# All eight products of the first weight group inside the input norm, norm parameters spread by TensorE, another order on VectorE

## The diff under test

Products 4 to 7 of the first pair move from the retention stage into the norm stage, so that 24 products are left to be spread over the steps of retention; ZR, where the products are kept, grows from 6 to 10 tiles. The four chunks of the second pair's weights are loaded and split in the norm stage too, at tiles 4 to 7. The two norm parameters no longer come by a transfer that repeats them on all 128 partitions: one row of each is loaded by ScalarE's queue, TensorE spreads it over the partitions by a matmul with a column of the identity, and ScalarE copies it to LNP. The sample rows are normed last and not fifth. On VectorE the order within a tile becomes statistics of the next tile, low half of the tile before, shift of this tile, gain of the next; the splits of the first pair's weights stand at tiles 1 and 2. On TensorE half a product stands between each two groups of transposes from the start, the first half product ahead of the second tile's transposes. In the retention stage the splits for pair 2 stand at steps 0, 1, 1 and 2 of pair 1, for pair 3 at steps 1 to 4 of pair 2. The diff is cut to its core: load order and wait counts of the later splits are left out.

```diff
@@ -147,7 +147,7 @@
         GQ = sb(tables, "R_GQ", [P, HP, P])
         KDEC = sb(tables, "R_KDEC", [P, HW])
         GCH = sb(tables, "R_GCH", [P, HP])
-        AHEAD, RING = 4, 6
+        AHEAD, RING = NT, NT + 2
         ZR = sb(tables, "R_ZR", [P, RING, 512])
         with ExitStack() as st:
             XN = sb(st, "XN", [P, 2, D])
...
@@ -156,9 +156,10 @@
             MV = sb(st, "MV", [P, 2, 2])
             VE = sb(st, "VE", [P, 2])
             RSTD = sb(st, "RSTD", [P, 2])
-            (g_in, const_in, stats_done, aggr_done, var_ready, rstd_ready, gained, scaled,
+            LNR = STG[:2, 0].rearrange("p k n -> p (k n)")
+            (row_in, const_in, spread_done, ln_ready, stats_done, aggr_done, var_ready, rstd_ready, gained, scaled,
              h_ready, turned, hi_ready, lo_ready, wlo, whi, tab_in, eps_ready, rows_zero, z_ready, copied) = sems(
-                "g_in const_in stats_done aggr_done var_ready rstd_ready gained scaled "
+                "row_in const_in spread_done ln_ready stats_done aggr_done var_ready rstd_ready gained scaled "
                     "h_ready turned hi_ready lo_ready wlo whi tab_in eps_ready rows_zero z_ready copied")
             CRAW = sb(st, "CRAW", [P, 4, P])
             SRAW = sb(st, "SRAW", [P, 2 * NB, P])
...
@@ -167,7 +168,7 @@
             w_in_s = sems("w_in_s0 w_in_s1 w_in_s2 w_in_s3")
             STG4 = sb(st, "STG4", [P, 4, 2, 512])
 
-            order = [*range(NT // 2), NT, *range(NT // 2, NT)]
+            order = [*range(NT), NT]
 
             def rows(i):
                 return P if order[i] < NT else NB
...
@@ -184,36 +185,30 @@
                             sp.wait_ge(rows_zero, BASE + 1)
                             sp.dma_start(HRES[:NB, NT], x_sample[:, 0, :]).then_inc(x_in[NT], 16)
 
-                    def load_ln(j, v, sem):
-                        sp.dma_start(LNP[:, j], v.rearrange("(a n) -> a n", a=1).broadcast_to([P, D])).then_inc(sem, 16)
-
-                    def load_w(c):
+                    def load_w(c, pair):
                         for k in range(2):
                             sp.dma_start(STG4[:, c, k].rearrange("p (j n) -> p j n", j=4),
-                                         w_in_v[:, 2 * c + k, 0:4, 0, :]).then_inc(w_in_s[c], 16)
+                                         w_in_v[:, 2 * c + k, 0:4, pair, :]).then_inc(w_in_s[c], 16)
 
                     load_x(0)
-                    load_ln(0, ln_in_g, g_in)
                     load_x(1)
-                    load_ln(1, ln_in_b, const_in)
-                    sp.dma_start(IDENT[:], c_ident).then_inc(const_in, 16)
+                    load_w(0, 0)
                     load_x(2)
-                    load_w(0)
+                    load_w(1, 0)
                     load_x(3)
-                    load_w(1)
-                    load_x(NT)
-                    load_w(2)
-                    load_x(4)
-                    load_w(3)
-                    load_x(5)
-                    load_x(6)
-                    load_x(7)
+                    load_w(2, 0)
+                    load_w(3, 0)
+                    for t in range(4, NT + 1):
+                        load_x(t)
                     sp.dma_start(SUMS[:], c_sum).then_inc(tab_in, 16)
                     sp.dma_start(CRAW[:2 * NCH, 0:3], conv_w.rearrange("a j (c f) -> c (a j) f", f=P)).then_inc(par_in, 16)
                     sp.dma_start(CRAW[:2 * NCH, 3], conv_b.rearrange("a (c f) -> (a c) f", f=P)).then_inc(par_in, 16)
                     sp.dma_start(SRAW[:2 * NCH], state_conv.rearrange("a b j (c f) -> c (a b j) f", f=P)).then_inc(par_in, 16)
                     for dst, src in ((ROPE, c_rope_ret), (DEC, c_decay), (GQ, c_gq), (KDEC, c_kdec), (GCH, c_gchunk)):
                         sp.dma_start(dst[:], src).then_inc(tab_in, 16)
+                    for c in range(4):
+                        sp.wait_ge(wlo, BASE + c + 1)
+                        load_w(c, 1)
                     sp.wait_ge(tab_in, BASE + 96)
                     clear_before(sp)
 
...
@@ -245,7 +240,7 @@
                     def shift(i):
                         t, u, n = order[i], i % 2, rows(i)
                         if i == 0:
-                            dve.wait_ge(const_in, BASE + 32)
+                            dve.wait_ge(ln_ready, BASE + 2)
                         dve.wait_ge(scaled, BASE + i + 1)
                         nc.vector.tensor_tensor(HRES[:n, t], XN[:n, u], LNP[:n, 1], ALU.add).then_inc(h_ready, 1)
 
...
@@ -256,26 +251,31 @@
                             HT[:, 1, :, ds(t * P, n)], PS[:, 2 * u:2 * u + 2].rearrange("p b (k n) -> p (b k) n", k=4)[:, :, :n],
                             S_ACT, HT[:, 0, :, ds(t * P, n)], ALU.mult, ALU.subtract).then_inc(lo_ready, 1)
 
-                    def split(c):
-                        dve.wait_ge(whi, BASE + c + 1)
-                        nc.vector.scalar_tensor_tensor(WS[:, 0, 1, 2 * c:2 * c + 2], STG4[:, c], S_W,
-                                                       WS[:, 0, 0, 2 * c:2 * c + 2], ALU.mult, ALU.subtract).then_inc(wlo, 1)
+                    def split(c, pair):
+                        dve.wait_ge(whi, BASE + 4 * pair + c + 1)
+                        nc.vector.scalar_tensor_tensor(WS[:, pair, 1, 2 * c:2 * c + 2], STG4[:, c], S_W,
+                                                       WS[:, pair, 0, 2 * c:2 * c + 2], ALU.mult, ALU.subtract).then_inc(wlo, 1)
 
                     stats(0)
-                    dve.wait_ge(g_in, BASE + 16)
+                    dve.wait_ge(ln_ready, BASE + 1)
+                    gain(0)
                     for i in range(NT + 1):
                         if i < NT:
                             stats(i + 1)
-                        gain(i)
+                        if i == 1:
+                            split(0, 0)
                         if i:
-                            shift(i - 1)
-                        if i >= 2:
-                            low(i - 2)
-                        if i in (2, 3):
-                            split(2 * i - 4)
-                            split(2 * i - 3)
-                    shift(NT)
-                    low(NT - 1)
+                            low(i - 1)
+                        shift(i)
+                        if i < NT:
+                            gain(i + 1)
+                        if i == 1:
+                            split(1, 0)
+                        if i == 2:
+                            split(2, 0)
+                            split(3, 0)
+                        if NT // 2 <= i < NT:
+                            split(i - NT // 2, 1)
                     low(NT)
                     dve.wait_ge(lo_ready, BASE + NT + 1)
                     nc.vector.tensor_copy(HTS[:].rearrange("p k a n -> p a k n"), HT[:, :, :, SEQ:])
...
@@ -313,12 +313,8 @@
                         if KD - 1 in ks:
                             mm.then_inc(z_ready, 1)
 
-                    low_half, high_half = range(0, KD // 2), range(KD // 2, KD)
-                    pieces = {2: ((0, low_half),), 3: ((0, high_half),), 4: ((1, low_half),), 5: ((1, high_half),),
-                              6: ((2, low_half),), 7: ((2, high_half),), 8: ((3, range(KD)),)}
-                    pe.wait_ge(const_in, BASE + 32)
-                    for i, t in enumerate(order):
-                        u, n = i % 2, rows(i)
+                    def turn(i):
+                        t, u, n = order[i], i % 2, rows(i)
                         pe.wait_ge(h_ready, BASE + i + 1)
                         if i >= 2:
                             pe.wait_ge(lo_ready, BASE + i - 1)
...
@@ -326,15 +322,38 @@
                             last = nc.tensor.transpose(PS[:, 2 * u + k // 4, (k % 4) * P:(k % 4) * P + n],
                                                        HRES[:n, t, k * P:(k + 1) * P], IDENT[:n, :n])
                         last.then_inc(turned, 1)
-                        if i == NT // 2 + 1:
-                            pe.wait_ge(par_in, BASE + 48)
-                            for j in range(4 + 2 * NB):
-                                src = CRAW[:2 * NCH, j] if j < 4 else SRAW[:2 * NCH, j - 4]
-                                mm = nc.tensor.transpose(PS[:, 4 + j // 10, (j % 10) * 2 * NCH:(j % 10 + 1) * 2 * NCH],
-                                                         src, IDENT[:2 * NCH, :2 * NCH])
-                            mm.then_inc(par_turned, 1)
-                        for m, ks in pieces.get(i, ()):
-                            project(m, ks)
+
+                    def turn_params():
+                        pe.wait_ge(par_in, BASE + 48)
+                        for j in range(4 + 2 * NB):
+                            src = CRAW[:2 * NCH, j] if j < 4 else SRAW[:2 * NCH, j - 4]
+                            mm = nc.tensor.transpose(PS[:, 4 + j // 10, (j % 10) * 2 * NCH:(j % 10 + 1) * 2 * NCH],
+                                                     src, IDENT[:2 * NCH, :2 * NCH])
```

(95 more changed lines are left out.)

## The program it belongs to

```
h = layer_norm(x, ln_in_g, ln_in_b)          # 1024 prompt rows and 8 sample rows, width 1024
z = h @ w_in                                 # 1024 x 3584: retention q, k, v, gate | attention q, k, v
q_r, k_r, v_r, g_r, q_a, k_a, v_a = split(z)
m = concat(swish(g_r) * head_norm(retention(q_r, k_r, v_r)), dilated_attention(q_a, k_a, v_a)) @ w_out
# then a norm, a convolutional feed-forward with a gate, and a last norm
```

## The kernel as it stood

| | us |
|---|---|
| median of 3 runs (lowest, highest) | 1443.62 (1442.38, 1444.29) |
| profiled execution, its own time | 1443.22 |
| span of the profiled execution | 1441.3 |
| TensorE (PE) busy | 1350.0 (94%) |
| VectorE (DVE) busy | 948.8 (66%) |
| ScalarE (ACT) busy | 555.9 (39%) |

### Its profile

How to read it: one execution, slowest core, us unless ns; L and a number is a source line. 1 busy time by engine, 2 the same in 40 slices (tenths; PEclk the granted TensorE clock), 3 DMA queues, 4 the chain that set the end, 5 groups by cost and what they waited for, 6 DMA issues and landing times. The chain is left out here.

```text
span 1441.3 us, 21969 instructions
## 1 busy us (share of the span) xinstructions
PE 1350.0 (94%) x8208; PEld 670.5 (47%) x8208; DVE 948.8 (66%) x1802; ACT 555.9 (39%) x894; POOL 410.3 (28%) x416
## 2 busy tenths in 40 slices
PE   3899999989999889799999999999999999999995
PEld 2455555545555444344444444444444444444442
DVE  8666776747756757576746885168851688516767
ACT  4332332246756731042224553045520455204522
POOL 2111010134343305023423442014420144202227
PEclk9999999999999989899999999999999999999998
DMA  7111111038667768530003321022210222102103
GB/s 256 30 31 45 36 39 35 13 103 168 122 132 160 151 154 254 184 130 8 9 0 108 88 75 43 1 73 75 78 40 0 76 72 79 38 0 81 52 0 124
DMA packets 183735, 114.05 MB, mean 79 GB/s; under 512 B 83551, under 2 KB 168495, under 8 KB 183367
## 3 DMA queue, kind: packets, MB, share of 16 engines
q1 hardware_dynamic: 183631, 112.65, 29.1%
HBM read 83.77 MB, written 10.15 MB: 65 GB/s over the span
## 5 line engine op out<-in xcount | busy, mean ns | idle before, releaser
L1935 PE MATMUL PS<-all_MT,all_WS 128*128 128x512 f16 x1056 | 238.9, 379 | 0.9 <-ACT ffn_UC L2154 0.8
L1993 PE MATMUL PS<-ffn_WD,ffn_HG 128*128 128x512 f16 x1032 | 223.9, 379 | 0.0
L1935 PE MATMUL PS<-all_HT,all_WS 128*128 128x512 f16 x792 | 183.6, 382 | 5.9 <-PEq L1501 2.8
L1935 PEld LDWEIGHTS PS<-all_MT,all_WS 128*128 128x128 f16 x1056 | 103.2, 99 | 121.1 <-ACT ffn_UC L2142 1.5
L1993 PEld LDWEIGHTS PS<-ffn_WD,ffn_HG 128*128 128x128 f16 x1032 | 100.8, 98 | 122.4 <-issue 1.3
L522 PE MATMUL PS<-all_WS,all_HT 128*128 128x512 f16 x672 | 150.9, 379 | 2.8 <-PEq L175 1.8
L2256 DVE SCALAR_TENSOR_TENSOR ffn_C<-ffn_UC,all_CWS,ffn_C 128x511 f32<-128x511 f32 (+1 forms) x132 | 136.8, 1037 | 23.7 <-ACT ffn_C L2123 19.3
L923 PE MATMUL PS<-all_WS,all_HT 128*128 128x384 f16 x744 | 127.9, 329 | 2.9 <-PEq L476 2.9
L2212 POOL TENSOR_TENSOR ffn_HG<-ffn_C,ffn_HG 128x1032 f16<-128x1032 f32 x22 | 62.3, 2831 | 239.2 <-ACT ffn_HG L2097 239.2
L1935 PEld LDWEIGHTS PS<-all_HT,all_WS 128*128 128x128 f16 x792 | 75.8, 98 | 100.4 <-ACT ffn_UC L2158 7.0
L2328 DVE SCALAR_TENSOR_TENSOR all_HRES<-PS,all_HRES 128x1024 f32<-128x1024 f32 x24 | 29.4, 1225 | 126.0 <-PE PS L1993 125.8
(11 more groups left out here) (276 smaller groups left out, 2185.8 us busy)
## 6 DMA issues: line engine op xcount, KB each, us to landing
all_WS<-in_w_down SPq DMA_DIRECT2D x22, 512.0 KB, 3.3
ffn_F<-in_w_up SPq DMA_DIRECT2D x21, 512.0 KB, 4.0
ffn_F<-in_w_up SPq DMA_DIRECT2D x42, 256.0 KB, 4.7
all_STG<-in_w_in SPq DMA_DIRECT2D x24, 256.0 KB, 3.3
all_STG<-in_w_in SPq DMA_DIRECT2D x32, 192.0 KB, 3.3
samples_KC<-in_cache_k_win SPq DMA_DIRECT2D x24, 256.0 KB, 3.8
all_HRES<-in_x_prompt SPq DMA_DIRECT2D x8, 512.0 KB, 6.3
out<-attention_QKV SPq DMA_DIRECT2D x64, 64.0 KB, 1.7
```

What stands on the lines that cost most here:

```text
L1935: mm = nc.tensor.matmul(out, UW[:, u, a, s, k], rhs(b, k), start=(start and k == ks[0] and (a, b) == (0, 0)), stop=(stop and k == ks[-1] a ...
L1993: mm = nc.tensor.matmul(db[:, half], HG[:, a, l, t * P:(t + 1) * P], WD[:, b, l, half * 512:(half + 1) * 512], start=(l == 0 and (a, b) == ...
```

## A guess before measuring

TensorE was taken as nearly full from the norm's end through retention. In the norm 2 + 11.5 + 2 - 9 - 1.5 gives about 5 us; less some 2 in retention, net about 3: 1440.5 us, 8 in 10 between 1433 and 1447.5.

## Timing with the edit

Slower: a run takes 1.1% more time than it did.

The changed kernel takes 1458.58 us (median of 4 runs, 1453.93 to 1460.54) against 1443.54 us before: 1.011 times as long, 95% interval 1.0084 to 1.0135. The profiled execution took 1457.41 us.

What follows compares the result with a forecast made beforehand.

Steps and rivals of the forecast that it cites:

- TensorE would run without gaps: Norm, from about 40 us: each tile gives TensorE a product and transposes, more than VectorE needs; 11.5 us of gaps fill.
- 2 us of slow matmuls: Norm: half of the 4.5 us lost as two half products ran slowly on TensorE was to be won back.
- the first tile about 2 us earlier: Start of the norm: first shift ahead of the second gain, gaining 2 us if spread parameters come by 9.41 us.
- 1.5 us off for the spreading: Start of the norm: spreading the norm parameters was to cost 1.5 us, subtracted from the gain.
- The first product's waits: Early norm: TensorE was to idle 9 us as its first product waits for VectorE's weight splits and norm work.
- all but 2 us of their 21.4: Retention: four moved products shorten 35 steps by 21.4 us in all, less some 2 us of new stalls.
- the prediction's strongest way to the other side: Retention: VectorE's chain sets most of the period, half of 21.4 us returns, about 1450 us; no separate chance given.
- the prediction's sum: Norm and retention: about 5 us won in the norm, some 2 us lost in retention, net about 3 us.

## Afterwards

### Why the prediction was wrong

**The main cause: a cycle between VectorE and ScalarE.** The change splits the second pair's weights in the norm, ScalarE the high half and VectorE the low one. VectorE's part stands right behind its gain of the next tile, and ScalarE's part behind its scaling of that same tile, which needs the gain. So for each of four tiles VectorE stood 3.56 us, 14.2 us in all, and a tile took 9.87 us where TensorE, when it does not wait, makes a product and a tile's transposes in 6.2. With VectorE's four splits taken one tile later and nothing else moved, the kernel took 1445.8 us instead of 1458.6; with ScalarE's four splits put ahead of its scaling, 1447.2 us. Of the 15.0 us that the change cost, that is 12.8 and 11.4 us by the medians, and 11.6 and 9.7 us when each run is set against the kernel before as measured beside it.

**The step that failed.** The prediction said that from about 40 us TensorE would run without gaps, since a tile gives it a product and transposes, more than VectorE needs for a tile. As far as work goes the two are about level: without its wait VectorE needs 6.3 us in such a tile (9.87 - 3.56), TensorE 6.2. That margin was thinner than the prediction had it, but it did no harm: with the wait gone TensorE was busy 24.00 us of the 24 between 57 and 81 us, at a granted clock of 1.00. What failed is that VectorE was counted by its work alone, and its wait for ScalarE's half of the split as nothing; it was 3.56 us a tile. The two orders, laid side by side, show the cycle: gain on VectorE, scaling and split on ScalarE, split on VectorE, and behind it the next gain.

VectorE did not pass the time with the statistics of the next tile, whose load had been issued by 16 us (between 44 and 57 us the DMA moved 2 GB/s): they began only behind the split, at 55.82 us. The Trainium skill ("TensorE: Matmul & The Clock Gate", section "Architectural detail: the array is 16× 32×32, not 1× 128×128") says that VectorE and ScalarE take their queues strictly first in, first out; the trace agrees.

**The idle time came back as slow matmuls.** The prediction counted on winning back 2 us of slow matmuls. Instead the changed kernel's TensorE was granted a clock of 0.79 between 57 and 81 us, behind gaps of 3.6 and 1.9 us, and 24 matmuls took 6.20 and 7.03 us instead of 5.34. The Trainium skill (the same page, section "HAM oscillation — how this bites in real kernels") says that waits between bursts of matmuls throttle the clock, so that the next burst starts at half rate; the trace agrees, for with the cycle cut the granted clock there is 1.00, and with only the loading of the parameters changed, and the cycle kept, it is 0.79 again.

**The second step that failed: the spreading of the parameters made the start later, not 2 us earlier.** The prediction had the first tile about 2 us earlier if the spread parameters came no later than the first gain of before, at 9.41 us, and took 1.5 us off for the spreading. TensorE waited until 6.6 us for the identity, the spreading took it 7.19 us, and ScalarE's copies followed, so that the first gain began at 11.50 us and the first transposes at 17.30 us (15.25 before). With the repeated transfers put back alone, the first transposes began at 11.81 us, and the kernel took 1453.2 us: so the new order itself was worth some 3.4 us at the start (15.25 - 11.81), and the spreading cost 5.5. While the cycle held, only 3.3 us of the 5.5 reached the end of the norm; with VectorE's splits a tile later in both runs, all of it did (86.31 and 80.76 us).

**What was right.** The first product's waits for the split weights and the first low half were put at 9 us and measured 9.7 (6.6 and 3.1). Retention, from which the four products were taken, was to give back all but 2 us of their 21.4, and gave back 19.3; the prediction's strongest way to the other side, half of it lost in retention, did not come true. TensorE's waits for VectorE's normalised tiles rose there from 3.8 to 5.9 us, which would account for the 2.1 us; that was not tried.

**The balance.** 9.6 us lost in the norm and 2.1 in retention make the 11.7 us by which the attention starts later. With both costs undone (VectorE's splits a tile later, and the repeated transfers) the kernel took 1440.8 us, no measurable difference from the kernel before (ratio 0.9965 to 1.0006): the attention then began 3.7 us earlier than in the kernel before, at 290.94 instead of 294.68 us. Of that, the end of the norm was 5.9 us better than before (80.76 us, against 65.35 us and four products of 5.34), and retention 2.2 us worse. So without the two costs the prediction's sum, 5 us won in the norm and 2 lost in retention, comes out nearly as it stood; that the 1440.8 us lies next to the 1440.5 us that were predicted is in part luck, since the kernel before took 1442.4 us beside this run and the difference is not clear of noise.

**What stays open.** Behind the start of the attention the profiles before and after differ by another 2.5 us. In six profiles of that same code the part took from 1144.7 to 1151.6 us, so a single pair can't tell whether this is an effect of the change. Why TensorE's waits in retention grew a little was not tried.

### What to carry to other kernels

Work that is passed from one engine to another within an iteration is best taken an iteration later, or made ahead of the instruction that waits for the other engine, as the two runs that cut the cycle did: write the two engines' orders side by side, and follow each instruction to what releases it until the path comes back to the same instruction; the length of that loop, and not the busy time of either engine, is the least time of an iteration. Here that loop was 9.87 us, with VectorE at work for 6.3 of them. Filler work that two engines share needs a place in both orders, and not only room in their busy time. And a preparation that is cheap in bytes was not cheap here, where it took a load, TensorE and ScalarE in a row ahead of the first tile.

### What was not expected of the hardware

Four float32 matmuls of 128x512 that sum over only two rows took 7.19 us at the start of the kernel, and the first gain began at 11.50 us; with the transfers that repeat a parameter on 128 partitions put back alone it began at 7.26 us. Between 57 and 81 us TensorE stood idle for 4.8 of 24 us and was granted a clock of 0.79, and the loss was nearly twice what its waits showed: the two groups of transposes and the two of 24 matmuls took another 4.0 us more than at the full clock (1.95 and 1.61 instead of 1.04 us, 6.20 and 7.03 instead of 5.34 us).
